# A weight ring carried on from the mixer stage into the output projection

## Chip, cores and metric

The kernel runs on one core of a Trainium2 chip. The metric is the time of one execution on the device, in microseconds (us), as the median of several runs. A profile is one execution recorded by the hardware profiler; its times count from the start of its span.

## The reference

One layer on 2048 tokens (and 16 meta tokens ahead of them) of width 1024. The stages around the change are the last two lines of the mixer and the first of the expert part:

```python
proj = h @ w_in
a_lin, a_gate, pb, cb, cc, cx, g_a, g_b, g_c = jnp.split(proj, SPLITS, axis=-1)
...
merged = jax.nn.sigmoid(g_a) * y_a + jax.nn.sigmoid(g_b) * y_b + jax.nn.sigmoid(g_c) * y_c
return merged @ w_out
...
x = x + hybrid_mixer(...)
x = x + hier_moe(rmsnorm(x, norm_ffn), ...)
```

All is float32. The kernel gets that precision from three products: each operand is split into a high half (a rounding copy) and a low half (what the rounding left, one subtraction), and hi*hi, hi*lo and lo*hi are summed.

## The kernel before

Three stages follow each other, each in a block of its own: a program for each of the five engines, with a barrier of all engines at its end. The change touches the first two.

**Mixer** (`mixer`). Tokens go in 4 chunks of 512. For each chunk 60 weight units of 128 x 1024 come through a ring of 4 buffers: SP loads unit n into `raw` once the low half of unit n-4 is made (`MixWeights.load`, L193, L181); ScalarE (ACT in the profile) copies it into `w_hi` (`split`, L329) when TensorE is done with unit n-4; GpSimd (POOL) subtracts it into `w_lo` (L462); TensorE (PE) takes both. `rows`, `h_hi`, `h_lo`, `u` and `v` hold the tokens' rows, their normed and turned halves, and two branches' inputs. The last 8 products of a chunk (12 matmuls each, on w_conv_out) go into two PSUM banks in turn; for each, VectorE (DVE) multiplies it by its gate (L652) and adds it to `m` (L655). When all 8 additions are made, ScalarE stores `m`, 2 MB, to `merged` in DRAM (L349). Behind the last store ScalarE waits until it has landed, and the block ends (L201).

**Projection and routing** (`project_and_route`). 16 tiles of 128 tokens. For each, SP loads the tile of `merged` (`m_raw`, L965) and of `x` (`xt`, L966), ScalarE copies the high half (`m_hi`, L1050), GpSimd subtracts the low half (`m_lo`, L1001), TensorE multiplies by w_out (48 matmuls, 24 in each of 2 banks; `part`), VectorE adds x (L1099), and the normed row (L1111) is turned (TensorE, L1236) and routed. Tile 0 goes row by row through w_out: the first two of its 8 rows are loaded when the kernel starts (`wo_raw`, L310), the others two buffers at a time from here (L989), ScalarE copies each (L1078) and VectorE subtracts it (L1194); TensorE takes row k when its low half is there. Behind the last copy ScalarE issues five loads of constants (L1081 to L1085), and only then goes on to tile 1. GpSimd, behind tile 0, makes constants (L1020 to L1029), clears a table in DRAM (L1033), waits for that, and goes on to tile 1. From tile 1 on all engines run a loop over tiles.

**Experts** (`experts`) is left as it is, apart from its line numbers.

Of the kernel before, what the change touches and what calls it, by code (L numbers as in the profile page):

```python
# [13 lines left out]
P = 128  # L14
D = 1024
# [19 lines left out]
RING = 4  # L35
UNITS, TILES, ACT_READS, DVE_READS = 60, 72, 40, 32
# [124 lines left out]

class MixWeights:

    def __init__(self, nc, ctx, w_in, w_conv_out, pool_w, w_sc_out):
        self.raw = [ctx.enter_context(nc.sbuf_tensor(f"raw{i}", [P, KD, P], F32)) for i in range(RING)]
        self.raw_loaded = [ctx.enter_context(nc.semaphore(f"raw_loaded{i}")) for i in range(RING)]
# [4 lines left out]
    def load(self, sp, n):  # L171
        at, raw, done = n % UNITS, self.raw[n % RING], self.raw_loaded[n % RING]
# [23 lines left out]
def mixer(nc, ident, x, meta, norm_mix, conv_w, conv_b, conv_ln_g, conv_ln_b, pool_scale, sc_w, w_out, wo_raw,  # L196
          wo_loaded, weights, merged):

    raw, raw_loaded = weights.raw, weights.raw_loaded
    ctx = ExitStack()  # L200
    with ctx:  # L201
# [10 lines left out]
        h_hi, h_lo = sb("h_hi", [P, KD, W], F32R), sb("h_lo", [P, KD, W], F32R)  # L212
        u = sb("u", [P, KC, UC + TC])
# [10 lines left out]
        def over(name, at, shape, dt=F32):  # L224
# [20 lines left out]
        v = sb("v", [P, KC, W])  # L245
# [15 lines left out]
        ln_step, stat_done, ln_act, m_step, merged_ready, merged_stored = map(  # L261
            sem, ("ln_step", "stat_done", "ln_act", "m_step", "merged_ready", "merged_stored"))
# [33 lines left out]
        def _(sp):  # L296
# [12 lines left out]
            for k in range(2):  # L309
                sp.dma_start(wo_raw[:, k, :], w_out.rearrange("a (k p) n -> p (a k) n", p=P)[:, k, :]).then_inc(wo_loaded[k], 16)  # L310
# [9 lines left out]
        def _(act):  # L320
            def split(n):
                if n >= CH * UNITS:
                    return
                s = n % RING
                act.wait_ge(raw_loaded[s], loaded(n))
                if n >= RING:
                    act.wait_ge(tile_done, unit_done(n - RING))
# [56 lines left out]
            for ch in range(CH):  # L384
# [55 lines left out]
                for pair in range(KC):  # L440
# [5 lines left out]
                    split(unit_out(ch, pair) + RING)  # L446
            store_merged(CH - 1)
            act.wait_ge(merged_stored, CH * 16)

        @block.gpsimd  # L450
        def _(pool):
# [6 lines left out]
            for n in range(CH * UNITS):  # L458
# [4 lines left out]
                                   ALU.subtract).then_inc(lo_made, 1)  # L463

# [415 lines left out]
def project_and_route(nc, ctx, ident, x, merged, w_out, norm_ffn, w_group, b_group, w_router, b_router,  # L880
                      x2, hf, table, weights, wo_raw, wo_loaded):
# [9 lines left out]
    with ExitStack() as inner:  # L891
# [32 lines left out]
        ps = inner.enter_context(nc.psum_tensor("ps_out", [P, 8, 512], F32))  # L924

# [3 lines left out]
        wo_hi_done, wo_split, consts, gains, made, m_hi_done, m_lo_done, half_done, x2_done = map(sem, (  # L929
            "wo_hi_done", "wo_split", "consts", "gains", "made", "m_hi_done", "m_lo_done", "half_done", "x2_done"))  # L930
# [10 lines left out]
        wo_v = w_out.rearrange("a (k p) n -> p (a k) n", p=P)  # L941
# [16 lines left out]
        def _(sp):  # L958
            def load(g, s):
# [5 lines left out]
                sp.dma_start(m_raw[i][:, :, :], merged_v[:, :, bass.ds(g * 4 * P + s * P, P)]).then_inc(m_loaded[i], 16)  # L965
# [31 lines left out]
        def _(pool):  # L997
# [21 lines left out]
            split(0, 0)  # L1019
# [24 lines left out]
        def _(act):  # L1044
            def split(g, s):

                act.wait_ge(m_loaded[s % 4], g * 16 + (s // 4 + 1) * 16)
                if s >= 2:
                    act.wait_ge(half_done, g * 8 + 2 * (s - 1))
                act.copy(m_hi[s % 2][:, :, :], m_raw[s % 4][:, :, :]).then_inc(m_hi_done, 1)  # L1050

            def squares(g, s):

                act.wait_ge(x2_done, g * 4 + (s + 1))
                act.activation(wo_raw[:, 0, :], x2t[s % 2][:, :], ACT.Square, accum_out=ms[:, 0:1]).then_inc(ms_step, 1)
# [760 lines left out]
```

## Time and profile before

| | |
|---|---|
| median of 3 runs | 2228.77 us (2228.3 to 2229.46) |
| the profiled execution, its time | 2231.18 us |
| its span | 2229.5 us |
| TensorE busy (matmul row) | 2014.4 us, 90% |
| VectorE busy | 1585.3 us, 71% |
| ScalarE busy | 804.7 us, 36% |
| GpSimd busy | 944.6 us, 42% |
| mixer | from the start to 1332 us |
| tile 0 of the projection, first matmul | 1339.89 us |
| tile 1, first matmul | 1366.41 us |

The span is what the profiler recorded between the first and the last instruction; the execution's own time has some microseconds around it. Matmuls overlap, so their busy time says when TensorE has work, not how well it is used. The granted clock (PEclk) is a share of full speed: 1.00 is 2.4 GHz, 0.50 is 1.2 GHz.

### The profile page before, as it was taken

Reading aid. Unit: us, or ns where it says so; the run is one execution under the profiler, and the core shown is the slowest. Engines: PE = TensorE matmul, PEld = TensorE weight load, DVE = VectorE, ACT = ScalarE, POOL = GpSimd, SP = SyncE. Lnnn points to the kernel's source line nnn. Section 1 sums busy time; section 2 is a strip of 40 time slices with the busy share of each in tenths; the row PEclk is TensorE's granted clock in tenths of the full one; section 3 lists DMA queues with packets and bytes.
Section 4 is the critical chain, followed back from the end, with each engine's and each line's share of the span. In section 5 each row is a group of like instructions: output and inputs, shape, how many; then the busy total and the mean of one; then the engine's idle time right before and its main releaser. Section 6 shows DMA issues by size and latency. Waiting matters only on the chain. (4 is left out here: it accounts for less than half of the span.)

```text
span 2229.5 us, 29898 instructions
## 1 busy us (share of the span) xinstructions
PE 2014.4 (90%) x9598; PEld 1661.8 (75%) x9599; DVE 1585.3 (71%) x2179; ACT 804.7 (36%) x1111; POOL 944.6 (42%) x683
## 2 busy tenths in 40 slices
PE   6999999999999999999999977999489999999900
PEld 6998888877888877888877766888467877777700
DVE  5987756997667998657997353555557677688747
ACT  4222342223342223332222322222245565576622
POOL 3455454445444445444555422333344444443400
PEclk9999999999999999999999998999689999999955
DMA  6323335333335333324333325347157677789668
GB/s 210 95 78 100 97 95 166 94 90 93 97 95 162 94 90 94 101 86 132 93 92 96 98 71 183 140 147 260 47 199 261 230 252 271 254 296 318 237 246 352
DMA packets 363211, 346.07 MB, mean 155 GB/s; under 512 B 19204, under 2 KB 326560, under 8 KB 361072
## 3 DMA queue, kind: packets, MB, share of 16 engines
q1 hardware_dynamic: 337824, 292.92, 40.8%
q0 software_dynamic: 16128, 34.39, 4.3%
q10 hardware_dynamic: 9168, 17.55, 2.1%
q8 instruction: 58, 0.95, 0.2%
q14 instruction: 33, 0.27, 0.0%
HBM read 303.09 MB, written 62.14 MB: 164 GB/s over the span
## 5 line engine op out<-in xcount | busy, mean ns | idle before, releaser
L462 POOL TENSOR_TENSOR w_lo<-raw,w_hi 128x1024 fp32r<-128x1024 f32 (+1 forms) x240 | 632.4, 2636 | 671.7 <-ACT w_hi L329 671.7
L158 PE MATMUL ps_mix<-h_hi,w_hi 128*128 128x512 f32 (+1 forms) x1696 | 635.9, 375 | 4.6 <-DVE h_lo L485 4.6
L159 PE MATMUL ps_mix<-h_lo,w_hi 128*128 128x512 f32 (+1 forms) x1696 | 635.7, 375 | 0.0
L160 PE MATMUL ps_mix<-h_hi,w_lo 128*128 128x512 f32 (+1 forms) x1696 | 633.3, 373 | 0.0
L503 DVE SCALAR_TENSOR_TENSOR acc<-u,conv_taps,acc 128x512 f32<-128x512 f32 x480 | 537.3, 1159 | 1.3
L158 PEld LDWEIGHTS ps_mix<-h_hi,w_hi 128*128 128x128 f32 x1696 | 319.8, 189 | 68.8 <-issue 5.3
L159 PEld LDWEIGHTS ps_mix<-h_lo,w_hi 128*128 128x128 f32 x1696 | 319.4, 188 | 61.7 <-issue 1.9
L160 PEld LDWEIGHTS ps_mix<-h_hi,w_lo 128*128 128x128 f32 x1696 | 320.0, 189 | 58.7
L329 ACT CAST w_hi<-raw 128x1024 fp32r<-128x1024 f32 (+1 forms) x240 | 241.1, 1005 | 241.8 <-PE ps_mix L160 241.3
L1527 DVE TENSOR_TENSOR w_lo<-w_raw,w_hi 128x1024 fp32r<-128x1024 f32 x128 | 150.8, 1220 | 41.4 <-ACT w_hi L1474 40.2
L158 PE MATMUL ps_moe<-w_hi,xg_hi 128*128 128x512 f32 x392 | 160.2, 409 | 18.3 <-DVE xg_lo L1581 15.9
L159 PE MATMUL ps_moe<-w_lo,xg_hi 128*128 128x512 f32 x392 | 155.9, 398 | 0.0
L160 PE MATMUL ps_moe<-w_hi,xg_lo 128*128 128x512 f32 x392 | 155.5, 397 | 0.0
L1474 ACT CAST w_hi<-w_raw 128x1024 fp32r<-128x1024 f32 x128 | 124.4, 1046 | 20.9 <-PEq L891 20.9
L158 PE MATMUL ps_out<-wo_hi,m_hi 128*128 128x512 f32 x256 | 106.5, 416 | 27.5 <-POOL m_lo L1001 22.2
L1426 POOL DMA_INDIRECT y<-y_sb,y_place x54 | 69.9, 1295 | 99.0 <-issue 71.3
L158 PEld LDWEIGHTS ps_moe<-w_hi,xg_hi 128*128 128x128 f32 x392 | 74.1, 189 | 40.3 <-DVE xg_lo L1581 16.7
L1001 POOL TENSOR_TENSOR m_lo<-m_raw,m_hi 128x1024 fp32r<-128x1024 f32 x16 | 38.1, 2382 | 154.8 <-ACT m_hi L1050 154.8
L160 PE MATMUL ps_out<-wo_hi,m_lo 128*128 128x512 f32 x256 | 102.0, 398 | 0.0
L159 PE MATMUL ps_out<-wo_lo,m_hi 128*128 128x512 f32 x256 | 101.9, 398 | 0.0
L1407 POOL DMA_INDIRECT xg<-hf,now x50 | 58.9, 1177 | 69.7 <-PE ps_moe L1616 39.5
L160 PEld LDWEIGHTS ps_moe<-w_hi,xg_lo 128*128 128x128 f32 x392 | 74.2, 189 | 18.1
(258 smaller groups left out, 2976.2 us busy)
## 6 DMA issues: line engine op xcount, KB each, us to landing
raw<-in_w_in SPq DMA_DIRECT2D x192, 512.0 KB, 3.8
w_raw<-in_w SPq DMA_DIRECT2D x128, 512.0 KB, 5.5
wd_raw<-in_w SPq DMA_DIRECT2D x32, 1024.0 KB, 7.5
y<-y SPq DMA_DIRECT2D x16, 1024.0 KB, 8.5
raw<-in_w_sc_out SPq DMA_DIRECT2D x32, 256.0 KB, 2.8
raw<-in_w_conv_out SPq DMA_DIRECT2D x16, 512.0 KB, 3.4
merged<-m ACTq DMA_DIRECT2D x4, 2048.0 KB, 11.6
m_raw<-merged SPq DMA_DIRECT2D x16, 512.0 KB, 5.1
```

The lines of the kernel that those rows point to most:

```text
L158: pe.matmul(out, w_hi, x_hi, start=start, stop=False)
L159: pe.matmul(out, w_hi, x_lo, start=False, stop=False)
L160: return pe.matmul(out, w_lo, x_hi, start=False, stop=stop)
L329: act.copy(w_hi[s][:, 0:ks, :], raw[s][:, 0:ks, :]).then_inc(hi_made, 1)
L462: pool.tensor_tensor(w_lo[s][:, 0:ks, :], raw[s][:, 0:ks, :], w_hi[s][:, 0:ks, :].bitcast(F32), ALU.subtract).then_inc(lo_made, 1)
L503: dve.scalar_tensor_tensor(out=acc[:, i, :], in0=src, scalar=conv_taps[:, k, i:i + 1], in1=acc[:, i, :], op0=ALU.mult, op1=ALU.add).then_i ...
L1001: pool.tensor_tensor(m_lo[s % 2][:, :, :], m_raw[s % 4][:, :, :], m_hi[s % 2][:, :, :].bitcast(F32), ALU.subtract).then_inc(m_lo_done, 1)
L1407: pool.indirect_dma_start(out=xg[:, i, :], out_offset=None, in_=hf, in_offset=bass.IndirectOffsetOnAxis(ap=now[:, 0:1], axis=0), bounds_ch ...
L1426: pool.indirect_dma_start(out=y, out_offset=bass.IndirectOffsetOnAxis(ap=place[i][:, 0:1], axis=0), in_=y_sb[:, i, :], in_offset=None, bou ...
L1474: act.copy(w13_hi[p][:, k, :], w13_raw[p][:, k, :]).then_inc(w13_hi_done[p], 1)
L1527: dve.tensor_tensor(w13_lo[p][:, k, :], w13_raw[p][:, k, :], w13_hi[p][:, k, :].bitcast(F32), ALU.subtract).then_inc(w13_split[p], 1)
```

## The change

The buffers that both stages use now lie at fixed places at the top of SBUF (`Top`): the 4 ring buffers `raw`, two of the four `w_hi` and `w_lo`, and `rows`, `h_hi`, `h_lo`, `u`, `v`. The 8 rows of w_out get a high and a low half each, at the places of `rows`, `h_hi`, `h_lo`, `u` and `v`. The ring runs on behind its 240 units: 240 to 243 and 245 to 248 are the 8 rows of w_out, 244 and 249 the merged tiles 0 and 1. Units 240 to 246 are loaded, copied and subtracted inside the mixer's block, the subtractions by GpSimd; 247 to 249 are loaded there, and copied and subtracted at the start of the next block. A copy into `rows`, `h` or `u` waits until the last product that reads them is done (`tile_ga` of the last chunk). Tile 0's halves lie in `w_hi[0]` and `w_lo[0]`, and later tiles use the same buffers (`m_raw`, `m_hi`, `m_lo` are `top.raw`, `top.hi`, `top.lo`).

ScalarE doesn't wait for the last merged store any more. SP does, in the next block, ahead of the load of merged tile 2. The two loads of w_out at the kernel's start, VectorE's 8 subtractions and the separate load of tile 0 leave.

```diff
+WO_UNIT = [240, 241, 242, 243, 245, 246, 247, 248]
+FIRST_UNIT, SECOND_UNIT, BY_MIXER, ALL_UNITS = 244, 249, 247, 250
...
+class Top:
...
+        slot = 4 * D
+        rows, h, u, v = 4 * slot, 4 * KD * W, 4 * KC * (UC + TC), 4 * KC * W
+        self.at = (nc.sbuf_top - (rows + 2 * h + u + v + 2 * RING * slot)) // 32 * 32
...
+        self.wo_hi, self.wo_lo = ([at_top(f"wo_{name}{k}", at + (2 * k + q) * slot, [P, D], F32R) for k in range(KD)]
+                                  for q, name in enumerate(("hi", "lo")))
...
     def load(self, sp, n):
+        if n in WO_UNIT:
+            sp.dma_start(self.raw[n % RING][:, :, :].rearrange("p k n -> p (k n)"),
+                         self.w_out[:, WO_UNIT.index(n), :]).then_inc(self.raw_loaded[n % RING], 16)
+            return
+        if n in (FIRST_UNIT, SECOND_UNIT):
...
-            for n in range(RING, CH * UNITS):
+            for n in range(RING, ALL_UNITS):
                 sp.wait_ge(lo_made, n - RING + 1)
+                if n == FIRST_UNIT:
+                    sp.wait_ge(merged_stored, 16)
                 weights.load(sp, n)
...
+                if n in WO_UNIT:
+                    act.wait_ge(turned, CH * 8)
+                    act.wait_ge(tile_done, tile_ga(CH - 1, KD - 1))
+                    act.copy(top.wo_hi[WO_UNIT.index(n)][:, :], raw[s][:, :, :].rearrange("p k n -> p (k n)")).then_inc(hi_made, 1)
+                    return
...
+            for n in range(CH * UNITS + RING, BY_MIXER):
+                split(n)
             store_merged(CH - 1)
-            act.wait_ge(merged_stored, CH * 16)
...
             load(0, 0)
-            for k in range(2, KD):
-                sp.wait_ge(wo_split, k - 1)
-                sp.dma_start(wo_raw[:, k % 2, :], wo_v[:, k, :]).then_inc(wo_loaded[k % 2], 16)
             load(0, 1)
+            sp.wait_ge(top.merged_stored, CH * 16)
             steps(sp, step, rounds=2)
...
-            split(0, 0)
+            pool.sem_inc(m_lo_done, 1)
+            for n in range(BY_MIXER, SECOND_UNIT):
+                k = WO_UNIT.index(n)
+                pool.wait_ge(hi_made, n + 1)
+                pool.tensor_tensor(wo_lo[k][:, :], m_raw[n % RING][:, :, :].rearrange("p k n -> p (k n)"),
+                                   wo_hi[k][:, :].bitcast(F32), ALU.subtract).then_inc(lo_made, 1)
...
-            for k in range(KD):
-                act.wait_ge(wo_loaded[k % 2], (k // 2 + 1) * 16)
-                act.copy(wo_hi[:, k, :], wo_raw[:, k % 2, :]).then_inc(wo_hi_done, 1)
-                if k == 1:
-                    split(0, 0)
+            act.sem_inc(m_hi_done, 1)
+            for n in range(BY_MIXER, SECOND_UNIT):
+                act.wait_ge(raw_loaded[n % RING], loaded(n))
+                act.copy(wo_hi[WO_UNIT.index(n)][:, :], m_raw[n % RING][:, :, :].rearrange("p k n -> p (k n)")).then_inc(hi_made, 1)
...
-                        pe.wait_ge(wo_split, k + 1)
+                        pe.wait_ge(lo_made, WO_UNIT[k] + 1)
```

ScalarE at the end of the mixer's block and the start of the next, before:

```order
L329 CAST w_hi2<-raw2 128x1024 [waits tile_done,raw_loaded2]
L430 ACTIVATE gates_a_51<-ps_mix 128x512 [waits tile_done]
L329 CAST w_hi3<-raw3 128x1024 [waits tile_done,raw_loaded3]
L349 DMA merged<-m 128x8x512 [waits merged_ready]
L201 UNCONDITIONAL_BRANCH [waits merged_stored]
L1043 UNCONDITIONAL_BRANCH [waits barrier_Pool_Activation_PE_DVE_SP_release]
L1078 CAST wo_hi<-wo_raw 128x1024 [waits wo_loaded0]
```

And now:

```order
L373 CAST w_hi3<-raw3_52 128x1024 [waits tile_done,raw_loaded3]
L368 CAST wo_hi0_62<-raw0_49 128x1024 [waits tile_done,turned,raw_loaded0]
L368 CAST wo_hi1_63<-raw1_50 128x1024 [waits tile_done,turned,raw_loaded1]
L368 CAST wo_hi2_64<-raw2_51 128x1024 [waits tile_done,turned,raw_loaded2]
L368 CAST wo_hi3_65<-raw3_52 128x1024 [waits tile_done,turned,raw_loaded3]
L373 CAST w_hi0_53<-raw0_49 128x1024 [waits tile_done,raw_loaded0]
L368 CAST wo_hi4_66<-raw1_50 128x1024 [waits tile_done,turned,raw_loaded1]
L368 CAST wo_hi5_67<-raw2_51 128x1024 [waits tile_done,turned,raw_loaded2]
L393 DMA merged<-m 128x8x512 [waits merged_ready]
L245 UNCONDITIONAL_BRANCH
L1104 UNCONDITIONAL_BRANCH [waits barrier_Pool_Activation_PE_DVE_SP_release]
L1142 CAST wo_hi6_68<-raw3_52 128x1024 [waits raw_loaded3]
```

Six of the eight copies of w_out and that of merged tile 0 (in `w_hi0`) have moved ahead of the store, and the wait on `merged_stored` is gone.

GpSimd around the same place, before (the mixer's last branch, then the next stage):

```order
L201 UNCONDITIONAL_BRANCH
L996 UNCONDITIONAL_BRANCH [waits barrier_Pool_Activation_PE_DVE_SP_gather]
L1001 TENSOR_TENSOR m_lo<-m_raw,m_hi 128x1024 [waits m_hi_done]
L1020 IOTA no_one 128x512
L1021 IOTA iota_i 128x32
```

And now, where `wo_lo6` and `wo_lo7` are the low halves of the last two rows of w_out:

```order
L517 TENSOR_TENSOR wo_lo3_73<-raw3_52,wo_hi3_65 128x1024 [waits hi_made]
L513 TENSOR_TENSOR w_lo0_55<-raw0_49,w_hi0_53 128x1024 [waits hi_made]
L517 TENSOR_TENSOR wo_lo4_74<-raw1_50,wo_hi4_66 128x1024 [waits hi_made]
L517 TENSOR_TENSOR wo_lo5_75<-raw2_51,wo_hi5_67 128x1024 [waits hi_made]
L245 UNCONDITIONAL_BRANCH
L1052 UNCONDITIONAL_BRANCH [waits barrier_Pool_Activation_PE_DVE_SP_gather]
L1079 TENSOR_TENSOR wo_lo6_76<-raw3_52,wo_hi6_68 128x1024 [waits hi_made]
L1079 TENSOR_TENSOR wo_lo7_77<-raw0_49,wo_hi7_69 128x1024 [waits hi_made]
L1081 IOTA no_one 128x512
L1082 IOTA iota_i 128x32
```

Seven subtractions are now ahead of the branch and two behind it, all of GpSimd's; tile 0's own one is among the seven.

## Rows read from the trace of the kernel before

**Rows 1.** The table of waits, 1320 to 1380: who waited for what, us, times, longest.
```profile
PE ps_out L158 <- POOL m_lo L1001: 22.2, 2, 16.4
```

**Rows 2.** TensorE's timeline: start, duration, instruction, [idle before it <- what ended it].
```profile
1339.89 0.79 PE L158 MATMUL ps_out<-wo_hi,m_hi 128*128 128x512 f32 x1 [16.38 <-POOL m_lo L1001]
...
1349.45 0.50 PE L158 MATMUL ps_out<-wo_hi,m_hi 128*128 128x512 f32 x1 [2.08 <-DVE wo_lo L1194]
...
1355.36 0.50 PE L158 MATMUL ps_out<-wo_hi,m_hi 128*128 128x512 f32 x1 [1.30 <-DVE wo_lo L1194]
...
1366.41 0.79 PE L158 MATMUL ps_out<-wo_hi,m_hi 128*128 128x512 f32 x1 [5.86 <-POOL m_lo L1001]
...
1376.86 1.04 PE L1236 MATMUL ps_out<-ident,hft 128*128 128x128 f32 x8
```

**Rows 3.** Windows: length, busy us (count) of PE, PEld, DVE, ACT, POOL, then PEclk.
```profile
1350.00:1354.00 4.00, 4.00 (x11) 2.62 (x9) 0.88 (x1) 1.00 (x1) 0.00 (x0) 0.57 0.78 220
1366.00:1371.00 5.00, 4.59 (x11) 3.62 (x12) 1.38 (x2) 2.48 (x4) 0.69 (x2) 0.50 0.29 117
1371.00:1400.00 29.00, 29.00 (x156) 24.74 (x155) 11.83 (x32) 7.52 (x13) 6.56 (x3) 1.00 0.42 145
```

**Rows 4.** ScalarE's timeline; ACTq rows are its issues of transfers.
```profile
1325.06 0.38 ACTq L349 DMA_DIRECT2D merged<-m  x1
1332.38 1.99 ACT L1078 CAST wo_hi<-wo_raw 128x1024 fp32r<-128x1024 f32 x2 [29.11 <-PEq L201]
...
1356.54 1.04 ACT L1078 CAST wo_hi<-wo_raw 128x1024 fp32r<-128x1024 f32 x1 [2.49 <-DMA wo_raw<-in_w_out]
...
1357.60 4.19 ACTq L1083 DMA_DIRECT2D b_log<-in_b_group  x1
...
1362.30 0.46 ACTq L1085 DMA_DIRECT2D g_ffn<-in_norm_ffn  x1
1362.80 1.04 ACT L1050 CAST m_hi<-m_raw 128x1024 fp32r<-128x1024 f32 x1 [5.21 <-issue]
```

**Rows 5.** Landing times by line: the four merged stores (L349), then the table's (L1033).
```profile
DMA to landing us min/median/max: 6.9/11.6/14.9
...
DMA to landing us min/median/max: 1.9/1.9/2.1
```

**Rows 6.** GpSimd's timeline.
```profile
1297.79 4.09 POOL L462 TENSOR_TENSOR w_lo<-raw,w_hi 128x1024 fp32r<-128x1024 f32 x1 [1.58 <-ACT w_hi L329]
1303.34 2.40 POOL L462 TENSOR_TENSOR w_lo<-raw,w_hi 128x1024 fp32r<-128x1024 f32 x1 [1.46 <-ACT w_hi L329]
1337.49 2.34 POOL L1001 TENSOR_TENSOR m_lo<-m_raw,m_hi 128x1024 fp32r<-128x1024 f32 x1 [31.76 <-ACT m_hi L1050]
1339.79 0.56 POOL L1020 IOTA no_one<- 128x512 int32 x1
...
1341.21 2.23 POOL L1033 DMA_DIRECT2D table<-no_one  x4
1364.02 2.34 POOL L1001 TENSOR_TENSOR m_lo<-m_raw,m_hi 128x1024 fp32r<-128x1024 f32 x1 [20.57 <-ACT m_hi L1050]
```

**Rows 7.** VectorE's timeline.
```profile
1297.33 2.29 DVE L645 TENSOR_TENSOR sa_lo<-acc,sa_hi 128x2048 fp32r<-128x2048 f32 x1
...
1305.30 0.99 DVE L655 TENSOR_TENSOR m<-m,tmp 128x512 f32<-128x512 f32 x1
...
1324.34 0.69 DVE L655 TENSOR_TENSOR m<-m,tmp 128x512 f32<-128x512 f32 x1
...
1367.25 1.22 DVE L1099 TENSOR_TENSOR x2t<-ps_out,xt 128x1024 f32<-128x1024 f32 x1 [8.24 <-DMA g_ffn<-in_norm_ffn]
...
1372.33 1.81 DVE L1111 SCALAR_TENSOR_TENSOR hft<-x2t,ms_ffn,g_ffn 128x1024 f32<-128x1024 f32 x1
```

**Rows 8.** The timelines of VectorE and GpSimd in the mixer's first chunk.
```profile
159.56 6.04 DVE L503 SCALAR_TENSOR_TENSOR acc<-u,conv_taps,acc 128x512 f32<-128x512 f32 x9
...
161.37 8.49 POOL L462 TENSOR_TENSOR w_lo<-raw,w_hi 128x640 fp32r<-128x640 f32 x2 [1.75 <-ACT w_hi L329]
```

More of the change, by code:

```diff
@@ L193, in load, with mixer @@
         sp.dma_start(raw[:, :, :], self.w_in[:, :, first:first + P]).then_inc(done, 16)
-def mixer(nc, ident, x, meta, norm_mix, conv_w, conv_b, conv_ln_g, conv_ln_b, pool_scale, sc_w, w_out, wo_raw,
-          wo_loaded, weights, merged):
-    raw, raw_loaded = weights.raw, weights.raw_loaded
+def mixer(nc, ident, x, meta, norm_mix, conv_w, conv_b, conv_ln_g, conv_ln_b, pool_scale, sc_w, top, weights, merged):
+    raw, raw_loaded, hi_made, lo_made, merged_stored = top.raw, top.raw_loaded, top.hi_made, top.lo_made, top.merged_stored
+    h_hi, h_lo, u, v, rows = top.h_hi, top.h_lo, top.u, top.v, top.rows
     ctx = ExitStack()
@@ L463, in _ @@
                                    ALU.subtract).then_inc(lo_made, 1)
+            for n in range(CH * UNITS, BY_MIXER):
+                s = n % RING
+                pool.wait_ge(hi_made, n + 1)
+                if n == FIRST_UNIT:
+                    pool.tensor_tensor(w_lo[s][:, :, :], raw[s][:, :, :], w_hi[s][:, :, :].bitcast(F32),
+                                       ALU.subtract).then_inc(lo_made, 1)
+                else:
+                    k = WO_UNIT.index(n)
+                    pool.tensor_tensor(top.wo_lo[k][:, :], raw[s][:, :, :].rearrange("p k n -> p (k n)"),
+                                       top.wo_hi[k][:, :].bitcast(F32), ALU.subtract).then_inc(lo_made, 1)
         @block.vector
@@ L877, in load, with project_and_route @@
                          ).then_inc(self.w13_loaded[slot][part], 16)
-def project_and_route(nc, ctx, ident, x, merged, w_out, norm_ffn, w_group, b_group, w_router, b_router,
-                      x2, hf, table, weights, wo_raw, wo_loaded):
+def project_and_route(nc, ctx, ident, x, merged, norm_ffn, w_group, b_group, w_router, b_router,
+                      x2, hf, table, weights, top):
     rec_all = ctx.enter_context(nc.sbuf_tensor("rec_all", [P, NT, REC], F32))
@@ L924, in project_and_route @@
         ps = inner.enter_context(nc.psum_tensor("ps_out", [P, 8, 512], F32))
+        top.below(nc)
         m_loaded = [sem(f"m_loaded{i}") for i in range(4)]
@@ L1047, in split @@
                 act.wait_ge(m_loaded[s % 4], g * 16 + (s // 4 + 1) * 16)
+                if isinstance(g, int) and g * 4 + s == 1:
+                    act.wait_ge(raw_loaded[SECOND_UNIT % RING], loaded(SECOND_UNIT))
                 if s >= 2:
@@ L1781, in build @@
         ident = kept.enter_context(nc.sbuf_tensor("ident", [P, P], F32))
-        wo_raw = kept.enter_context(nc.sbuf_tensor("wo_raw", [P, 2, D], F32))
-        wo_loaded = [kept.enter_context(nc.semaphore(f"wo_loaded{i}")) for i in range(2)]
-        with ExitStack() as stage:
-            mix = MixWeights(nc, stage, w_in, w_conv_out, pool_w, w_sc_out)
-            mixer(nc, ident, x, meta, norm_mix, conv_w, conv_b, conv_ln_g, conv_ln_b, pool_scale, sc_w, w_out,
-                  wo_raw, wo_loaded, mix, merged)
+        top = Top(nc, kept)
+        mixer(nc, ident, x, meta, norm_mix, conv_w, conv_b, conv_ln_g, conv_ln_b, pool_scale, sc_w, top,
+              MixWeights(top, w_in, w_conv_out, pool_w, w_sc_out, w_out, merged), merged)
         weights = ExpertWeights(nc, kept, w1, w3, w2)
-        rec_all, counts = project_and_route(nc, kept, ident, x, merged, w_out, norm_ffn, w_group, b_group,
-                                            w_router, b_router, x2, hf, table, weights, wo_raw, wo_loaded)
+        rec_all, counts = project_and_route(nc, kept, ident, x, merged, norm_ffn, w_group, b_group,
+                                            w_router, b_router, x2, hf, table, weights, top)
         x2_ahead = kept.enter_context(nc.sbuf_tensor("x2_ahead", [P, AHEAD, D], F32))
```

76 lines of the change are left out of this document (44 added, 32 removed).

## The prediction

> **What bounds the kernel now.** The table of waits around the change of stage comes first: TensorE stood 22.2 us, in two waits, for the subtraction that makes the low half of a merged tile [rows 1]. TensorE's own timeline shows where: 16.38 us ahead of the first matmul of tile 0 at 1339.89, and 5.86 us ahead of tile 1 at 1366.41, with three waits of 1.3 to 2.1 us in between (two of them shown) for halves of w_out [rows 2]. Before this stretch the mixer keeps TensorE busy, and behind it too: from 1371 to 1400 the matmul row is busy 29.00 of 29.00 us at a granted clock of 1.00, that is 2.4 GHz [rows 3]. So the stretch from the mixer's last product to tile 1 is a hole in front of work that TensorE paces, and what is cut out of it should reach the end of the kernel. I call the start of tile 1 T1; it is 1366.41 now.
>
> What makes the hole is read from ScalarE's timeline [rows 4]. The last merged store goes out at 1325.06 and lands after 6.9 us, the least of the four [rows 5], at 1331.96; only then does the block end, and the first copy of the next stage starts at 1332.38, 0.42 us later. Tile 0 then walks through eight rows of w_out, two buffers at a time, each loaded, copied and subtracted. The last copy starts at 1356.54; five loads of constants are issued behind it, one of which holds the issuing engine for 4.19 us, and only behind them, at 1362.80, is tile 1 copied, its subtraction following at 1364.02 [rows 4, 6]. All of that is ahead of T1.
>
> **The change part by part.** All times below are on the clock of the trace of before.
>
> *The longer ring.* Units 240 to 246 (six rows of w_out, and merged tile 0) are loaded, copied and subtracted while the mixer's last eight output products run. ScalarE has only seven copies there, and nothing waits behind them but the store. GpSimd is the slow one. Its last subtraction now ends at 1303.34 + 2.40 = 1305.74 [rows 6]; seven more follow without a pause, beside VectorE's eight additions L655, one every (1324.34 - 1305.30) / 7 = 2.72 us [rows 7]. The two collide: the subtraction that starts at 1297.79 takes 4.09 us, and ends 2.26 us behind the VectorE subtraction of 1297.33 to 1299.62; the addition of 1305.30 takes 0.99 us, and ends 0.55 us behind the GpSimd one [rows 6, 7]. I take them to alternate: 2.26 + 0.55 = 2.81 us a round, seven rounds to 1325.41, and the last addition at 1325.96, where it now ends at 1324.34 + 0.69 = 1325.03. **Cost 0.9 us.** TensorE's products do not wait for the additions, so nothing else moves. If the two did not collide at all the cost is nothing (low end); the other end is a rival below.
>
> *No wait for the store.* Store issue at 1326.0, 0.38 us of issuing, and the same 0.42 us for barrier and branch as now [rows 4]: the next stage starts at 1326.8.
>
> *Tile 0.* Its halves are made, and rows 0 to 5 of w_out too. TensorE starts at some 1327.1 and needs 48 matmuls at 2.72 / 12 = 0.227 us [rows 7], 10.9 us. It will have been idle for over 3 us. After 5.86 us of idleness the granted clock was 0.50 (1.2 GHz) from 1366 to 1371, after 2.08 us 0.57 from 1350 to 1354 [rows 2, 3]; tile 1 lost by it: its first 36 matmuls, up to the transposes at 1376.86, took 10.45 instead of 8.2 us [rows 2], 2.2 us. I add 2.1 and get 1340.1 for the end of tile 0.
>
> *Rows 6 and 7.* ScalarE copies them at 1326.8 and 1327.8 (1.04 us each), GpSimd subtracts from 1327.9 on, twice 2.34 us [rows 6], until 1332.6. TensorE reaches row 6 after 36 matmuls, 1335.3 at the earliest. No wait.
>
> *Tile 1, by GpSimd.* Behind these it makes its constants (1341.21 - 1339.79 = 1.42 us) and issues four stores of the table in 2.23 us [rows 6], which land 1.9 us after each issue starts [rows 5]; it waits for them, as it does now, where that wait is covered by 20 us. From 1332.6 that is 1.42 + 3.7, 1337.7, and the subtraction of tile 1 ends at 1340.1. That is the **lower bound of T1**.
>
> *Tile 1, by ScalarE.* The copy needs the constants' loads issued. From the last w_out copy to it now pass 1362.80 - 1356.54 = 6.26 us [rows 4]; from 1327.8 that gives 1334.1, which would be covered. But the merged store is now still on the same queue. The load that held the issuer for 4.19 us had 0.46 us or less of work of its own, like its neighbour at 1362.30 [rows 4], so an issue here does wait for what the queue still carries. The store lands at 1326.0 + 6.9 = 1332.9 alone; the 1.0 MB of x for tiles 0 and 1, loaded beside its 2 MB, can make that 1336.3 at most. The copy then starts between 1333.8 (two issues of 0.46 us behind the landing) and 1341.4 (the hold of 4.19 us whole, and the two issues); halfway is 1337.6, and one copy and one subtraction later T1 is 1341.2. **T1 = 1341.2**, between the bounds 1340.1 and 1344.9, since nothing shown is nearer to one end. Saved: 1366.41 - 1341.2 = 25.2 us.
>
> The Trainium skill, "DMA: Bandwidth & Descriptors", section on queues, rings and completion order, says that the descriptors of one queue are consumed in ring order on each DMA engine. No row of this trace has a load behind a store on one queue; by that rule the hold comes whole behind the store, T1 would be 1343.2 rather than 1341.2, and the time 2 us longer.
>
> *Tile 1 itself.* Ahead of it TensorE idles 1.1 us instead of 5.86. After the 1.30 us ahead of 1355.36 [rows 2] matmuls went on at the higher clock. So the 2.2 us of slow clock go, if the transposes in its middle are ready: T1 + 8.2 = 1349.4. They need the last constant, issued 0.5 us ahead of the copy (1337.1), landed 4.95 us later as now (1362.30 to 1367.25 [rows 4, 7]), and 1374.14 - 1367.25 = 6.9 us from the addition to the normed row [rows 7]: 1349.0. Just in time. **Saved 2.1 us**, nothing at the other end.
>
> *At nothing.* Two w_out loads leave the kernel's start; SP is bound there by the ring's subtractions. VectorE's eight subtractions of w_out leave; it idled between them. Other addresses for rows, h, u, v and the weights: no instruction gets another form. From tile 2 on the program is the same, and TensorE paces it.
>
> Sum: -0.9 is inside T1; 25.2 + 2.1 = 27.3, say 27 us. The profiled execution took 2231.18 us (its span 2229.5): 2204.2. The median of the runs is 2.4 us below it, 2228.77: **2201.8 us**.
>
> **The rivals.**
>
> 1. *The engine change stalls.* The instructions of the next stage lie behind two taken branches, and the store's wait now hides their fetching for every engine but ScalarE. Against it: ScalarE itself takes both branches behind the wait and is at work within 0.42 us [rows 4]. For it: no row shows TensorE or GpSimd doing so without cover. At 1.9 us a fetch (the shortest landing in [rows 5]), twice, less the 0.4 already counted, T1 is 3.4 us later: 2205.2. Chance 0.10. The Trainium skill, "Runtime: NRT & Kernel Launch", section on instruction fetch mechanics, has such a rule: a taken branch out of the prefetched window stalls for a fetch.
>
> 2. *The constants come late.* The store takes as long as the slowest of the four, 14.9 us [rows 5], and everything on its queue with it: landing 1340.9, copy 1346.0, T1 1349.5, and TensorE has idled 9 us, so that the slow clock stays. Saved 16.9: 2211.9. Chance 0.08.
>
> 3. *VectorE starves.* Nine VectorE taps in a row (159.56, 6.04 us) kept two GpSimd subtractions at 8.49 us together [rows 8]. If seven GpSimd subtractions in a row do the same to VectorE, the first addition waits until 1305.74 + 7 x 2.40 = 1322.5, the reader of the next product behind it until 1323.7, and TensorE makes five products (13.6 us, and 2.1 for the slow clock) after that; 1.4 us later the store leaves, at 1340.8 instead of 1326.0. Saved 27.3 - 14.8 = 12.5: 2216.3. Chance 0.07.
>
> 4. *Slower.* The tiles that every mixer product reads move to other addresses. Were each of the 5088 mixer matmuls (0.227 us) slower for it by 3%, 7 ns, that is 35 us, less 27: 2237. It decides from 2.3% on. Against it: the last eight products read four slots of the ring in turn and come 2.72 us apart [rows 7]. Chance 0.02.
>
> 5. *No gain.* Something behind tile 1 holds the end. Then 2229. The busy row behind 1371 [rows 3] speaks against it. Chance 0.03.
>
> **How the numbers follow.** My forecast holds 0.70, from 2198.5 (no collision, T1 1339.2, and a microsecond for the median) to 2207.5 (T1 1344.9 and the slow clock kept). With rival 1 inside and the range drawn to 2208, 0.80 is held; the late constants, the starved VectorE and the two last rivals are left out. A measurement of this kernel can tell some 0.2% (4.5 us) from no change. Faster by more: 0.70 + 0.10 + 0.08 + 0.07 = 0.95. Within: 0.03. Slower by more: 0.02.
>
> **What would show it.** The first matmul of ps_out at 1327 to 1328 with a wait of 3 to 4 us, tile 1 at 1340 to 1344; additions L655 (now under another line) near 1 to 1.6 us in the last eight rounds, and the last one at 1326; between store and first copy about 0.8 us; the tile 1 copy right behind the constants. I am wrong if the first matmul comes after 1330 (branch or collision), if tile 1 comes after 1345 (constants), or if the mixer before 1300 is longer than now.

## The result and the profile after

The changed kernel takes **2212.18 us** (median of 4 runs, 2210.51 to 2213.06) against 2229.02 us (4 runs) for the kernel before beside it: ratio 0.992, 95% interval 0.9908 to 0.9932. A later repeat gave 2211.14 against 2228.52, ratio 0.9915 (0.9899 to 0.9932). Its profiled execution took 2210.51 us, its span 2208.8. The kernel is 16.8 us faster where I forecast 27, and its time lies outside the range, above it.

TensorE's waits between 1300 and 1372 (us in total, times, longest), which answer to [rows 1]: the 22.2 us behind GpSimd's subtraction are 1.7 now.

```profile
PE ps_out L162 <- PEq L245: 3.1, 1, 3.1
PE ps_out L162 <- POOL w_lo L1057: 1.7, 1, 1.7
PE ps_out L1294 <- DVE hft L1173: 0.2, 1, 0.2
```

TensorE's timeline of the changed kernel, beside [rows 2]: tile 0, tile 1, the transposes inside tile 1.

```profile
1331.38 0.77 PE L162 MATMUL ps_out<-wo_hi,w_hi 128*128 128x512 f32 x1 [3.13 <-PEq L245]
1346.92 0.50 PE L162 MATMUL ps_out<-wo_hi,w_hi 128*128 128x512 f32 x1 [1.66 <-POOL w_lo L1057]
1355.54 1.09 PE L1294 MATMUL ps_out<-ident,hft 128*128 128x128 f32 x8 [0.17 <-DVE hft L1173]
```

No wait is left inside tile 0, and tile 1 starts 19.5 us earlier than in [rows 2]. I had said 25.2. Its windows (columns as in [rows 3]; the last three are PEclk, DMA share, GB/s) show the granted clock at 0.50 behind the 3.13 us of idleness and 1.00 from 1339 on. They also show the DMA engines full while tile 0 runs.

```profile
1331.00:1335.00 4.00, 3.62 (x9) 2.91 (x10) 0.00 (x0) 1.99 (x2) 2.60 (x2) 0.50 0.95 340
1335.00:1339.00 4.00, 4.00 (x15) 3.20 (x14) 0.26 (x2) 0.00 (x0) 3.93 (x10) 0.72 1.00 325
1339.00:1343.00 4.00, 4.00 (x19) 3.34 (x18) 0.00 (x0) 1.01 (x1) 1.71 (x4) 1.00 1.08 272
1352.00:1380.00 28.00, 27.84 (x149) 23.55 (x149) 13.01 (x40) 7.98 (x13) 7.17 (x3) 1.00 0.45 150
```

ScalarE's timeline, beside [rows 4]. The first copy of the next stage comes 0.90 us behind the store's issue (forecast 0.80). Two loads hold the issuer for 5.25 and 3.53 us, and tile 1 is copied behind them.

```profile
1330.38 0.38 ACTq L393 DMA_DIRECT2D merged<-m  x1
1331.28 1.05 ACT L1142 CAST wo_hi<-raw 128x1024 fp32r<-128x1024 f32 x1 [8.06 <-PEq L245]
...
1331.74 5.25 ACTq L1144 DMA_DIRECT2D w_log<-in_w_router  x1
...
1337.02 3.53 ACTq L1145 DMA_DIRECT2D b_log<-in_b_group  x1
...
1341.99 1.05 ACT L1113 CAST w_hi<-raw 128x1024 fp32r<-128x1024 f32 x1 [8.72 <-issue]
```

GpSimd's timeline, beside [rows 6]. Seven subtractions follow from 1310.09 on, 2.8 us each; at the end the subtraction of tile 1 waits 3.81 us for the table's stores. Its first row is the one to remember: the mixer's last weight subtraction starts at **1307.74, not at 1303.34** [rows 6].

```profile
1307.74 2.40 POOL L507 TENSOR_TENSOR w_lo<-raw,w_hi 128x1024 fp32r<-128x1024 f32 x1 [1.58 <-ACT w_hi L373]
1310.09 11.32 POOL L517 TENSOR_TENSOR wo_lo<-raw,wo_hi 128x1024 fp32r<-128x1024 f32 x4
1321.38 2.85 POOL L513 TENSOR_TENSOR w_lo<-raw,w_hi 128x1024 fp32r<-128x1024 f32 x1
...
1332.40 4.69 POOL L1079 TENSOR_TENSOR wo_lo<-raw,wo_hi 128x1024 fp32r<-128x1024 f32 x2 [2.60 <-ACT wo_hi L1142]
...
1338.47 2.23 POOL L1094 DMA_DIRECT2D table<-no_one  x4
1344.51 2.35 POOL L1057 TENSOR_TENSOR w_lo<-raw,w_hi 128x1024 fp32r<-128x1024 f32 x1 [3.81 <-DMA table<-no_one]
```

The landing times beside [rows 5]: the four table stores (L1094) take twice as long as before.

```profile
DMA to landing us min/median/max: 3.1/3.6/4.2
```

VectorE's timeline, beside [rows 7]. Each of the first rows starts when a product of 12 matmuls is done. The first intervals are 2.81 us, the later ones 2.72; before, all of the last seven were 2.72.

```profile
1309.02 0.69 DVE L707 TENSOR_TENSOR tmp<-ps_mix,gates_a 128x512 f32<-128x512 f32 x1 [5.12 <-PE ps_mix L164]
...
1311.83 0.69 DVE L707 TENSOR_TENSOR tmp<-ps_mix,gates_a 128x512 f32<-128x512 f32 x1 [1.14 <-PE ps_mix L164]
...
1314.64 0.69 DVE L707 TENSOR_TENSOR tmp<-ps_mix,gates_a 128x512 f32<-128x512 f32 x1 [1.13 <-PE ps_mix L164]
...
1325.63 0.69 DVE L707 TENSOR_TENSOR tmp<-ps_mix,gates_a 128x512 f32<-128x512 f32 x1 [0.85 <-PE ps_mix L164]
...
1328.35 0.69 DVE L707 TENSOR_TENSOR tmp<-ps_mix,gates_a 128x512 f32<-128x512 f32 x1 [0.77 <-PE ps_mix L164]
1329.08 1.27 DVE L710 TENSOR_TENSOR m<-m,tmp 128x512 f32<-128x512 f32 x1
```

**Where the difference is.** Both traces hold 9598 matmuls in the same order, so the same matmul can be compared. After minus before: 0.00 us at the 500th, +1.82 at the 3000th, +4.39 at the 6000th, +4.74 at the mixer's last; -19.50 at the start of tile 1; -21.32 at the transposes; -20.50 at the last one. The mixer has grown by 4.7 us, a little with every chunk, and behind the 500th matmul TensorE's waits in it are no longer than before (5.6 us in seven places, 5.9 before). TensorE's timeline in the last chunk shows which matmuls are slower. Here are the first matmuls of four weight units (24 matmuls with h each), in ring buffers 0, 1, 2 and 3, and of the unit behind them:

```profile
1029.11 0.39 PE L162 MATMUL ps_mix<-h_hi,w_hi 128*128 128x512 f32 x1
...
1034.65 0.40 PE L162 MATMUL ps_mix<-h_hi,w_hi 128*128 128x512 f32 x1
...
1040.22 0.39 PE L162 MATMUL ps_mix<-h_hi,w_hi 128*128 128x512 f32 x1
...
1045.82 0.39 PE L162 MATMUL ps_mix<-h_hi,w_hi 128*128 128x512 f32 x1
...
1051.41 0.39 PE L162 MATMUL ps_mix<-h_hi,w_hi 128*128 128x512 f32 x1
```

The intervals are 5.54, 5.57, 5.60 and 5.59 us, and this pattern of four repeats through the first third of the chunk; before, each is 5.56. For the output products it is the other way round: buffers 0 and 1 (two products each) give 2.81 us, buffers 2 and 3 give 2.72. The cost goes by buffer, which points to addresses. Buffers 0 and 1 lie with h in `Top`, which by the layout of the program starts 129,248 bytes into a partition: 96 over a multiple of 128. Buffers 2 and 3, sa and the other tiles lie on multiples of 128.

### The profile page after: what moved, and what is told of

Same layout as the page of the kernel before. It is cut to its first block and busy times, and to the rows that moved or that the text cites. A ratio compares the mean times of both kernels' runs of the same rounds, so it can differ in the third digit from the quotient of the medians.

```text
span 2208.8 us, 29910 instructions
## 1 busy us (share of the span) xinstructions
PE 2017.3 (91%) x9598; PEld 1661.6 (75%) x9599; DVE 1581.3 (72%) x2171; ACT 804.1 (36%) x1111; POOL 969.2 (44%) x691
## 5 line engine op out<-in xcount | busy, mean ns | idle before, releaser
L507 POOL TENSOR_TENSOR w_lo<-raw,w_hi 128x1024 fp32r<-128x1024 f32 (+1 forms) x240 | 625.4, 2607 | 683.1 <-ACT w_hi L373 683.1
L162 PE MATMUL ps_out<-wo_hi,w_hi 128*128 128x512 f32 x256 | 105.1, 411 | 4.8 <-PEq L245 3.1
L164 PE MATMUL ps_out<-wo_hi,w_lo 128*128 128x512 f32 x256 | 101.3, 396 | 0.0
L163 PE MATMUL ps_out<-wo_lo,w_hi 128*128 128x512 f32 x256 | 101.0, 394 | 0.0
L1465 POOL DMA_INDIRECT xg<-hf,now x50 | 61.8, 1236 | 61.4 <-POOL now L1458 27.3
L163 PEld LDWEIGHTS ps_moe<-w_lo,xg_hi 128*128 128x128 f32 x392 | 74.4, 190 | 15.6
```

The costliest lines, as they stand in the source:

```text
L162: pe.matmul(out, w_hi, x_hi, start=start, stop=False)
L163: pe.matmul(out, w_hi, x_lo, start=False, stop=False)
L164: return pe.matmul(out, w_lo, x_hi, start=False, stop=stop)
L507: pool.tensor_tensor(w_lo[s][:, 0:ks, :], raw[s][:, 0:ks, :], w_hi[s][:, 0:ks, :].bitcast(F32), ALU.subtract).then_inc(lo_made, 1)
L1465: pool.indirect_dma_start(out=xg[:, i, :], out_offset=None, in_=hf, in_offset=bass.IndirectOffsetOnAxis(ap=now[:, 0:1], axis=0), bounds_ch ...
```

## The experiments

Two marks serve all of them: the start of GpSimd's last weight subtraction of the mixer (1303.34 before, 1307.74 after; the kernel's start moves it by up to 0.7 between executions), and the mixer's growth, which is the difference to the trace of before at the mixer's last matmul less that at the 500th (4.74 after). The intervals of the ratios of the changed kernel, e1, e2, e5 and e6 overlap, so what the addresses do is read from these marks and from distances within a trace, not from the medians.

### e1: the block of tiles on a multiple of 64

```diff
-        self.at = (nc.sbuf_top - (...)) // 32 * 32
+        self.at = (nc.sbuf_top - (...)) // 64 * 64
```

> Theory: the mixer of the changed kernel is 4.4 us longer because two of its four weight buffers start 32 bytes off a multiple of 64 in a partition. With the whole block of tiles 32 bytes lower, 24 matmuls take 5.56 us with every one of the four buffers again (now 5.56, 5.56, 5.59, 5.60), GpSimd's last weight subtraction of the mixer starts at 1303.0 to 1304.0 instead of 1307.74, and the time falls by 4 to 6 us, to 2206 to 2208. Rival 1: it is the region of the memory (top or bottom, next to the loads of the ring), not the 32 bytes: start at 1307.7 and the time stays 2210.5 to 2213. Rival 2: a multiple of 128 is what counts (the two buffers are then at 64 of 128): also unchanged.

Measured: 1306.24, growth 3.1, 2212.29 us (ratio 0.9913, 0.989 to 0.9936). The units with h are back at 5.56 or 5.57 us in all four buffers, but the first output products stay 2.80 us apart. The theory as stated (an operand off 64) covers only a part.

### e2: only the weights on a multiple of 64

```diff
-        self.at = (...) // 32 * 32
+        self.at = (... + 32)) // 64 * 64
...
-        at = 2 * RING * slot
+        at = 2 * RING * slot + 32
```

> Only the weight buffers, which TensorE loads as the stationary operand, and the raw ring are at multiples of 64; rows, h, u, v and so all halves of w_out, which it reads as the moving operand, stay 32 bytes off. Theory (stationary operand): the same as with all of them at 64, last subtraction of the mixer at 1303.0 to 1304.0, time 2206 to 2208. Rival (moving operand h): last subtraction at 1307.7, time 2210.5 to 2213.

Measured: 1308.43, growth 5.3, 2215.73 us (0.9928, 0.9905 to 0.9951). In the stretch of the last chunk that is shown above, the units with h are 5.56 to 5.58 us in all four buffers. The mixer has grown more than that of the changed kernel itself (5.3 against 4.7; the medians don't tell the two apart), so "the stationary operand alone" falls, and "the moving operand alone" too: that expected no change.

### e3: the kernel before, with its weights 32 bytes further

```diff
+        sb("ahead", [P, 8])
         w_hi = [sb(f"w_hi{i}", [P, KD, P], F32R) for i in range(RING)]
         w_lo = [sb(f"w_lo{i}", [P, KD, P], F32R) for i in range(RING)]
+        sb("behind", [P, 24])
```

> The kernel before with nothing but 32 bytes ahead of its eight weight buffers, so that all four pairs, not two, start off a multiple of 64 (tiles behind keep their multiple of 64). Theory: the slow blocks of 24 matmuls, 5.60 instead of 5.56 us, become all of them; the cost is about 1.6 ns for each of some 5000 to 6000 matmuls, twice that of two buffers or a little more: last subtraction of the mixer at 1311 to 1314 instead of 1303.34, time 2237 to 2240. Rival (region, or other tiles): 1303.3 and 2228 to 2230.

Measured: 1309.34, growth 6.4, and the output products 2.80 us apart with all four buffers; 2236.61 us against 2231.97, ratio 1.0023 (1.001 to 1.0036). Thirty-two bytes, with nothing else changed, make the kernel before slower. The size is less than expected, since most units with h cost 5.57 us; the first 22 of the last chunk and some others cost 5.60, at the same addresses.

### e4: the wait for the last store put back

```diff
             store_merged(CH - 1)
+            act.wait_ge(merged_stored, CH * 16)
```

> The changed kernel with ScalarE's wait for the last store put back. Theory: the first product of tile 0 starts 0.9 us behind the landing of the store instead of at 1331.4: at 1338 to 1346 for a landing 6.9 to 14.9 us after an issue at 1330.4; the constants' loads are then held by nothing; tile 1 starts 13 us behind the first product, at 1351 to 1359 instead of 1346.9; time 4 to 12 us longer than the changed kernel (2215 to 2224). Rival: the wait was covered by the fetching of code or by the GpSimd work: tile 1 at 1347 to 1348, time 2211 to 2213.

Measured, in one execution: first product at 1337.88, tile 1 at 1354.30, 2219.61 us. The wait is worth 7.4 us at tile 1 (the transposes are 8.5 us later), so it was not covered. ScalarE's timeline shows what goes with it: behind a store that has landed, the loads that were held for 5.25 and 3.53 us take 0.60 and 0.62.

```profile
1337.76 1.04 ACT L1143 CAST wo_hi<-raw 128x1024 fp32r<-128x1024 f32 x1 [14.57 <-PEq L245]
...
1338.22 0.60 ACTq L1145 DMA_DIRECT2D w_log<-in_w_router  x1
...
1338.85 0.62 ACTq L1146 DMA_DIRECT2D b_log<-in_b_group  x1
```

### e5: the block on a multiple of 128

```diff
-        self.at = (nc.sbuf_top - (...)) // 32 * 32
+        self.at = (nc.sbuf_top - (...)) // 128 * 128
```

> New theory, after the runs with 64: what counts is where the two operands of one matmul start against each other, modulo 128 bytes. In the changed kernel the output products (operands sa) take 2.81 us per product with the two weight buffers that are 32 or 64 bytes off sa, 2.72 us with the two others. With the whole block of tiles on a multiple of 128 every pair stands as in the kernel before: all eight last products 2.72 us apart (save for the one or two with a DMA beside them), 24 matmuls with h 5.56 us for every buffer, GpSimd's last weight subtraction of the mixer at 1303.0 to 1304.3, time 4 to 5 us below the changed kernel, 2206 to 2209. Rival: 64 was enough and the rest has another cause (loads, GpSimd): first four products 2.80 us, last subtraction at 1305.5 to 1306.5, 2208 to 2212.

Measured: 1302.44, growth -0.3, all intervals of output products 2.72 us, units with h 5.56 (some 5.58); 2208.16 us (ratio 0.990, 0.9882 to 0.9918). VectorE's timeline of this run, to set beside the one above:

```profile
1303.63 0.69 DVE L707 TENSOR_TENSOR tmp<-ps_mix,gates_a 128x512 f32<-128x512 f32 x1 [4.91 <-PE ps_mix L164]
...
1306.35 0.69 DVE L707 TENSOR_TENSOR tmp<-ps_mix,gates_a 128x512 f32<-128x512 f32 x1 [0.95 <-PE ps_mix L164]
...
1309.07 0.69 DVE L707 TENSOR_TENSOR tmp<-ps_mix,gates_a 128x512 f32<-128x512 f32 x1 [0.86 <-PE ps_mix L164]
```

The mixer's growth is gone, whole, by moving the block 96 bytes; so it isn't the region of the memory either. The first product comes at 1326.08 and tile 1 at 1341.19. By its mark this trace runs 0.9 us ahead of that of before; on the clock of the forecast these are 1327.0 (forecast 1327.1) and 1342.1 (1341.2).

### e6: the rows of h on multiples of 128 as well

```diff
-        rows, h, u, v = 4 * slot, 4 * KD * W, ...
+        rows, h, u, v = 4 * slot, 4 * KD * (W + 16), ...
-        self.h_hi = at_top("h_hi", at + rows, [P, KD, W], F32R)
+        self.h_hi = Ahead(at_top("h_hi", at + rows, [P, KD, W + 16], F32R))
```

(`Ahead` adds 16 to every column index; h_lo likewise.)

> The kernel with 128, and the rows of h (eight of 528 columns, 2112 bytes, so that every second one starts 64 bytes off) padded to 544 columns with the tokens from a multiple of 128 on. Theory: all h products then pair like the sa products: 24 matmuls in 5.44 instead of 5.56 us, 0.2267 instead of 0.2317 us each; some 4000 of them make 18 to 21 us, GpSimd's last weight subtraction of the mixer at 1282 to 1286, time 2185 to 2190. Rival: the 0.2317 us come from somewhere else (what reads or writes h beside it): 5.56 us, 1303 to 1304 and 2206 to 2209.

Measured: 5.57 us, 1303.12, growth 0.3, 2206.62 us (0.9899, 0.9881 to 0.9917). The theory falls for h: its 0.232 us per matmul does not come from the rows that start 64 bytes off.

### e8: the kernel before, with all tiles but the raw ring 32 bytes further

```diff
+        sb("ahead", [P, 8])
         mean_of = sb("mean_of", [P, P])
```

> The kernel before with 32 bytes ahead of all tiles of the mixer but the raw ring: no operand starts on a multiple of 64, but every pair stands to each other as before. Theory (place against each other): 24 matmuls with h 5.56 us, products 2.72 us, last weight subtraction at 1303 to 1304, 2228 to 2232. Rival (place of each operand by itself): 5.57 to 5.60 and 2.80 us, 1308 to 1311, 2234 to 2238.

Measured, in one execution: 1303.42, growth -0.1, output products 2.72 us, units with h 5.56; 2226.68 us. No operand is on a multiple of 64 any more, and nothing is slower. It is the place of the two operands **against each other** that counts. The runs together, by the interval between the last output products; where buffers differ in a run, they stand apart:

| start of the weights less start of sa, modulo 128 | runs | us per product |
|---|---|---|
| 0 | before; e8; e5; e6; buffers 2 and 3 of after, e1, e2 | 2.72 |
| 32 | e3 | 2.80 |
| 64 | buffers 0 and 1 of e1, e2 | 2.80 |
| 96 | buffers 0 and 1 of after | 2.81 |

This run also measures the hole of [rows 2] a second time: tile 1 starts at 1364.18, 2.2 us earlier than in the profile that I had, with the same mixer.

### e9: GpSimd's wait for the table behind tile 1

```diff
-            for s in scattered:
-                pool.wait_ge(s, 32)
             steps(pool, step)
...
                     split(g, s + 1)
+                if isinstance(g, int) and g == 0 and s == 0:
+                    for q in scattered:
+                        pool.wait_ge(q, 32)
```

> The changed kernel with GpSimd's wait for its four table stores moved behind its subtraction of tile 1. Theory: the landing of these stores, at 1344.5, released that subtraction; now the copy of ScalarE does, which ends at 1343.2, so that the subtraction starts at 1343.2 to 1343.4 and tile 1 at 1345.5 to 1345.8 instead of 1346.92: 1.1 to 1.4 us less, 2209 to 2212. Rival: the copy waits in turn for something the stores move (the queue of the constants): no change in the start of tile 1.

Measured, in one execution: tile 1 at 1346.56, 2214.27 us. The table no longer released tile 1, but ScalarE's loads were held for 6.30 and 3.68 us this time, and its copy started at 1343.00. Of the expected 1.1 to 1.4 us, 0.36 came (some 0.5 with the later start of this kernel set aside), and nothing at the transposes, where 1.56 us of waiting for the normed row took its place. The two paths to tile 1 end within a microsecond of each other, so either has to be shortened with the other.

### e10 and e11: the constants on SyncE's queue, without and with e9

```diff
-            act.dma_start(w_log[:, :, 0:N_GROUPS], ...).then_inc(consts, 16)
...
+            sp.dma_start(w_log[:, :, 0:N_GROUPS], ...).then_inc(consts, 16)
...
             load(0, 0)
...
+                    dve.wait_ge(top.merged_stored, CH * 16)
                 dve.wait_ge(half_done, g * 8 + 2 * (s + 1))
```

> The kernel with the tiles at 128, with the five loads of constants issued by SyncE, ahead of x for tiles 0 and 1, not by ScalarE behind the last store (VectorE's first addition now waits for that store by itself). Theory: what held ScalarE's copy of tile 1 for 9.6 us was the store on its own queue; on SyncE's queue the loads take 0.4 to 0.7 us of issuing each, the copy of tile 1 starts at 1328 to 1332 instead of 1337.5, and the gain lands by 1334, so that the wait of 2.32 us ahead of the transposes for the normed row goes. The start of tile 1 is then up to GpSimd alone: its four table stores are issued by 1335.4, and with a landing like that of the kernel before (1.9 us) tile 1 starts at 1339 to 1340 instead of 1341.19. Time 2 to 4.5 us less than with 128 alone. Rival: the table stores land as late as now (5.4 us behind the start of their issue), because the merged store still moves: tile 1 at 1340.9 to 1341.3, only the 2.3 us of the transposes gained. Second rival: the loads are as slow on SyncE's queue, the hold is that of the engines that move the bytes: nothing gained.

Measured in e10: ScalarE copied tile 1 at 1328.02 as expected, but tile 1 started at 1344.32, 3.1 us later than in e5; 2210.42 us (0.9924, 0.9907 to 0.994). The table's stores now landed 6.6 us after their issue (3.5 in e5), and GpSimd waited for them until 1341.93. And the load of b_group held its issuer here too, on a queue with no store on it (SyncE's timeline):

```profile
1328.42 3.40 SPq L1046 DMA_DIRECT2D b_log<-in_b_group  x1
```

> The same, with GpSimd's wait for its table stores behind its subtraction of tile 1. Theory: nothing but TensorE's tile 0 is then ahead of tile 1: first product 1326.1, 13 us with the slow clock, tile 1 at 1339.0 to 1339.4 with no wait on GpSimd, no wait ahead of the transposes; 4 to 4.5 us below the kernel with 128 alone, 25 to 26 us below the kernel before (ratio 0.988 to 0.989). Rival: tile 1 or its transposes wait for x, which now stands behind five loads on SyncE's queue: the addition x2 later than 1341, and the gain is smaller than with the constants alone.

Measured in e11: tile 1 at 1339.48 with no wait. But VectorE's addition waited for x until 1341.83, the rival's case: TensorE idled 1.88 us at the transposes, its granted clock fell to 0.63 (1350 to 1354), and another 1.6 us went. 2206.3 us (0.9894, 0.9876 to 0.9912).

### e12 and e13: x of tile 0 ahead of the constants; the changed kernel again

```diff
+            load(0, 0)
             sp.dma_start(w_log[:, :, 0:N_GROUPS], ...).then_inc(consts, 16)
...
-            load(0, 0)
             load(0, 1)
```

> The last kernel (tiles at 128, constants on SyncE's queue, GpSimd's wait for the table behind tile 1) with the row block of x for tile 0 issued ahead of the five constants instead of behind them. Theory: there the addition for tile 0 waited for x until 1341.83, 1.9 us behind the end of tile 0, so that TensorE idled 1.88 us ahead of the transposes and fell to the lower clock behind them. Now the addition starts as soon as tile 0 ends, at 1339.9 to 1340.3, the wait ahead of the transposes is 0 to 0.5 us, the granted clock stays at 1.00 from 1342 on, and tile 3 starts 2 to 3.5 us earlier than in the last kernel; median 2202 to 2205, ratio to the kernel before 0.987 to 0.989. Rival: the last constant, now behind the x of tile 0, or the store's landing sets the addition: the wait ahead of the transposes stays at 1.5 us or more and the time at 2205 to 2207.

> The changed kernel once more, beside the last one on one chip. Theory (place of the tiles): the mixer's marks come back to 0.1 us (first 1307.7 for GpSimd's last weight subtraction of the mixer), the median is 5 to 9 us above that of the kernel with 128 and the moved loads.

Measured in e12: addition at 1340.80, wait at the transposes 0.38 us, granted clock 1.00 from 1338 to 1358; **2203.25 us** against 2228.52, ratio 0.989 (0.9872 to 0.9908). In e13: 1307.52, growth 4.7, 2211.14 us. With tiles at 128, the loads moved and one wait put later, the kernel is 7.9 us below the changed one on the same chip. TensorE's timeline of e12 has one wait between its first product and the end of tile 1:

```profile
1326.07 0.76 PE L162 MATMUL ps_out<-wo_hi,w_hi 128*128 128x512 f32 x1 [3.52 <-PEq L245]
...
1348.55 1.09 PE L1297 MATMUL ps_out<-ident,hft 128*128 128x128 f32 x8 [0.38 <-DVE hft L1176]
```

## Why the prediction was wrong, step by step

**The step that failed** is the line "At nothing": "Other addresses for rows, h, u, v and the weights: no instruction gets another form." The form is the same, the time is not: 4.7 us over the mixer, of which the matmuls with h make 2.6 and those with sa, the branch's sc and d 2.1 (sums of their intervals, after less before). e5 takes all of it away, e13 shows it again. Of it 4.4 us reach the next stage, since the last addition, and with it the store, follows GpSimd's subtractions, and their mark has moved by 4.4. Rival 4 had named this mechanism, but priced it at 7 ns a matmul and held it to be decisive only from 2.3% on; measured it is 0.5 ns for each of the 5088 matmuls with h and 2.5 ns for each of the 864 others. The row against it, four buffers 2.72 us apart [rows 7], could not speak: in the kernel before all four stand alike to the other operand, so the row holds one case, not two.

My three signs of being wrong all came: first product behind 1330, tile 1 behind 1345, a longer mixer. The first two were to mean a branch, a collision or late constants; less the mixer's 4.4 us they are 1327.0 and 1342.5, and would not have come.

**The longer ring** was right: last addition forecast at 1325.96, found at 1330.35 less the mixer's 4.4, 1325.95. The round of GpSimd and VectorE on each other is (1321.38 - 1310.09) / 4 = 2.82 us, forecast 2.81; it is 2.82 in e5 too, where the products come every 2.72, so it is not their pace.

**No wait for the store** was right and is worth 7.4 us by e4, one execution. Rival 1, a stall at the change of engine program, did not come: first product 1.00 us behind the store's issue.

**Tile 0** was mis-sized: 13.9 us instead of 13.0 (1331.38 to 1345.26), the slow clock cost 3.0 and not 2.1. It hid behind the next term.

**Tile 1**: the midpoint for ScalarE's copy was met (1341.99 less 4.4 is 1337.6), which is luck, as it was no more than halfway between bounds 7.6 us apart; and GpSimd, not this copy, released tile 1. I had given its table stores 1.9 us to land, from a row in which little else moved; with the store, x and the constants on the DMA engines they took up to 4.2. T1 came at 1342.5 (1346.92 less 4.4), forecast 1341.2: 1.3 us. The changed kernel's transfers between 1320 and 1350 (KB each, us to landing) show the store itself later than the 6.9 us that I took:

```profile
merged<-m ACTq DMA_DIRECT2D x1, 2048.0 KB, 9.8
```

My reading of the hold in [rows 4], that an issue waits for what its queue still carries, is not borne out as it stands. Two loads are held, not one. The router's weights took 5.25 us to issue behind the store, 5.90 in e5 and 6.30 in e9, but 0.60 in the kernel before and in e4, where the store had landed, and 1.52 on SyncE's queue in e10. The load of b_group was held for 4.19 us in [rows 4], where the store had landed 25 us before, and for 3.40 in e10, with no store on its queue, but only 0.62 in e4. I had also written that no row has a load behind a store on one queue. SyncE's timeline of the kernel before has such rows, and there the load is issued in 0.44 us while the store of 0.5 MB ahead of it still moves (it lands at 1377.4):

```profile
1374.17 0.34 SPq L973 DMA_DIRECT2D hf<-hft  x1
1374.55 0.44 SPq L965 DMA_DIRECT2D m_raw<-merged  x1
```

The Trainium skill, "DMA: Bandwidth & Descriptors", section "Queues, rings and completion order", says that on each DMA engine descriptors are consumed in ring order. I had drawn from it a hold for the whole of the store, with T1 at 1343.2. The first profile fits that: the last merged store landed 9.8 us after its issue, at 1340.1, and the issue of the second held load ended at 1340.55. In e5 and e9 it ended 0.25 and 0.43 us ahead of the store's landing, so it isn't the landing that ends the hold.

**Tile 1 itself**: 36 matmuls in 8.62 us instead of 10.45, 1.8 saved, forecast 2.1. The transposes were just in time (0.17 us of waiting). This term came true in one of two profiles of the kernel. In e13 TensorE waited 1.93 us for tile 1 instead of 1.66, its granted clock was 0.57 from 1347 to 1351 (1.00 in the first profile), and the same matmuls took 9.90 us. TensorE's timeline of e13:

```profile
1346.94 0.59 PE L162 MATMUL ps_out<-wo_hi,w_hi 128*128 128x512 f32 x1 [1.93 <-POOL w_lo L1057]
```

**The base.** The sum by the profiles: 27.3 forecast; 4.4, 1.3 and 0.3 are missing at the transposes (21.3 found), and 0.8 goes in the stages behind. That leaves 20.5, as measured at the last matmul. The medians differ by 16.8 only, and this was a second mistake: I took the saving from one profile and subtracted it from the median whole. The two profiled executions differ by 20.7 us in time; that of before took 2.2 us more than its median, that of the changed kernel 1.7 less than its own, and 16.8 is what remains. That the 2.2 us lie in the hole is likely and not shown: from the mixer's last matmul to tile 1 it was 2.3 us shorter in e8 and 2.4 in e3, both edited kernels with one profile each. The changed kernel's other runs took 1.4 to 2.6 us more than its profiled one. In e13, 1.3 us went in tile 1, and the change of stage between 1563 and 1635 took 2.1 us more than in the first profile; what sets that was not tried.

So the addresses are the largest miss but not the whole of it: e5, without them, takes 2208.16 us, 21.6 below the kernel before beside it, and still misses the range, which ends at 2208.

**Open**: why the place of two operands against each other costs time; why matmuls with h take 0.232 us at any of these places but 0.227 with sa, why e3's units with h change from 5.57 to 5.60 us at the same addresses, and why 64 bytes apart costs h hardly anything (e1) but sa 0.08 us a product; what holds the loads of the router's weights and of b_group.

## What to carry over

When tiles move, compare addresses too: keep both operands of a matmul at the same place modulo 128 bytes (4.7 us here), and before calling a move free, look for a row that holds two different cases of it. Price a landing from a row with as much traffic beside it as there will be, not from the quietest one. Set a saving that is read in one profile against several executions of the same stretch before taking it from a median.

## What was not expected of the hardware

A matmul of 128x512 in this kernel takes 226.7 ns with the weights at the same place modulo 128 bytes as the moving operand (sa), and 233 to 234 ns with them 32, 64 or 96 bytes off (12 matmuls, runs before, e3, e1 and after); whether each is on a multiple of 64 by itself makes no difference (e8). And TensorE's idle time of 1.88 us (e11) and 2.32 us (e5) ahead of the transposes was followed by a granted clock of 0.63 (1350 to 1354) and 0.75 (1354 to 1358), by which another 1.6 us went in each; the 1.80 us in e6 was followed by no such loss. The length of the wait alone doesn't tell: ahead of tile 1, 1.93 us in e13 was followed by 0.57 and 2.72 us in e1 by 1.00 (1347 to 1351 in both).
